# Transposed input and half-depth chunk order in the first head, token halves in the last four chunks of a two-block kernel

## Chip, cores and metric

One core of one Trainium2 chip runs the whole program. The metric is the device time of one execution in microseconds, as the median of three runs. Everything below is about this one core: its matrix engine TensorE (PE; PEld is its weight load), VectorE (DVE), ScalarE (ACT), GpSimd (POOL), and the queue of SyncE (SP), which issues most of the DMAs.

## What is computed

Two blocks in float32 on x with 256 tokens and 2048 channels. What matters here is the beginning of the first block and the end of the second:

```python
h = rms_norm(x, g_norm)              # row scale of each token times a gain per channel
p = h @ w_in                         # q, k, v, z; 8 heads
# per head: rope(q), rope(k), decayed causal q k^T, times v, group norm, times silu(z)
h = x + retention @ w_out
...
e = (p_emb @ w_ple_proj) * sigmoid(x3 @ w_ple_gate)      # 256 x 2048
out = x3 + rms_norm(e, g_ple)
```

Between them lie a pooling layer, a gated delta rule, a long convolution and their projections.

## The kernel before

**Chunks.** Every large weight matrix is cut into chunks of 256 rows by 512 columns (512 KB). There are 900 of them in one DRAM array in the order of use, and they go through a ring of four slots (RING). For each chunk SP loads raw (L332, `chunk`), ACT rounds it into whi (L531, `split_hi`), DVE takes the rest into wlo (L902, `split_lo`), and PE multiplies: `chunk_a` (L1521 to L1523) does, for 2 contraction tiles and 2 token tiles, the three products hi by hi, hi by lo and lo by hi, 12 matmuls with 512 columns each. SP may refill a slot when wlo of the chunk before in it is made (lo_done); ACT may overwrite whi when PE has multiplied that chunk (multiplied); PE waits for lo_done. ACT and DVE run the split of chunk j+4 in turn j of their loops, and each engine takes its instructions strictly in the order of the program: all orders are written out by hand in the five engine programs, with waits on semaphores.

**The first head.** The operand on the other side must stand with channels on the partitions. x is loaded by token in four quarters into H (L335), PE transposes each with 8 matmuls by the identity (`spread`, L1546), ACT multiplies by the gain and rounds into aH (L541), and DVE makes aL (L913). Quarters 0 and 1 are transposed ahead of the first chunk, 2 and 3 after chunks 1 and 3; PE waits for aL (t_lo) ahead of chunks 0, 2, 4 and 6. Head i has 24 chunks: 8 for q and k (PSUM banks 0, 1), 8 for v (2, 3) and 8 for z (4, 5). In between, by chunk number j, stand the row sum of squares of x (ACT after j = 4), rope on DVE (j = 7), its transposes on PE (j = 11), the scores (15), the product with v (19), and the group norm (19, 20). The transposes of head i stand after chunk 1 of the next (`head_tail`). rot (256 KB) and dmask (1536 KB) are loaded through POOL's own queue at L407 and L408, after the first four splits.

**The end.** The last 32 chunks are the gate matrix in four column blocks b of 8 chunks. After the last chunk of each, ACT takes the sigmoid of both token halves (L891, 1024 elements per partition), DVE multiplies it into eb (L1490) and ACT sums the squares (L550). After block 3, DVE totals the squares (L918), POOL makes the row scale of both token tiles with two operations (L413, L415), DVE applies g_ple to the last quarter (L1498) and writes eight results of 128x512 (L1504), quarter by quarter with both tokens, and SP stores each quarter (512 KB, L395) when its two results are there.

Of the kernel before, what the change touches and what calls it, by code (L numbers as in the profile page):

```python
# [93 lines left out]
def build(nc, dram):  # L94
    with ExitStack() as outer:
# [428 lines left out]
        def _(act):  # L524
# [356 lines left out]
            for b in range(4):  # L881
# [6 lines left out]
                done(act, q, K16 - 1)  # L888
                if b:
                    act.wait_ge(es_sb, b)  # L890
                nc.scalar.activation(sgp[:], PS[:, 2 * (b % 2):2 * (b % 2) + 2], ACT.Sigmoid).then_inc(sp_sb, 1)  # L891
                act.wait_ge(es_sb, b + 1)
                squares(M_PLE, b, quarter(eb, b), junk2[:, 1])
# [1182 lines left out]
```

## Time and profile before

| | |
|---|---|
| median of three runs | 2704.01 us (2703.56 to 2704.59) |
| the profiled execution: time | 2705.86 us |
| its span on the core | 2704.2 us |
| TensorE busy | 2666.8 us (99%) |
| VectorE, ScalarE, GpSimd busy | 1703.4, 1235.5, 161.2 us |
| read from and written to HBM | 489.89 MB and 3.16 MB, 182 GB/s over the span |

Durations and start times come from the profiled execution. Its time is 1.66 us above its span and 1.85 us above the median of the runs. Durations of matmuls overlap: the time from one start to the next is the price. Waits of an engine that is not the bottleneck cost nothing.

### The profile page before, as it was taken

The page shows a single profiled execution, that of the slowest core. Times are in us where ns is not written, and L with a number is a line of the kernel's source. Part 1 is how long each engine was busy: PE and PEld are TensorE (multiplying, and loading weights), DVE is VectorE, ACT ScalarE, POOL GpSimd, SP SyncE. Part 2 cuts the span into 40 slices and gives each one's busy share as a digit, 9 for nine tenths or more (in the row PEclk, how much of TensorE's full clock was granted, in tenths as well). Part 3 has the DMA queues.
Part 4 walks back from the last instruction along what each step waited for, and adds up shares of the span by engine and source line. Part 5 has one row for each costly group of instructions (what it writes and reads, how often), then busy time and mean ns, then how long its engine had stood idle before and what let it go on. Part 6 is the DMA issues. An engine that isn't in the chain of part 4 may idle for free.

```text
span 2704.2 us, 38890 instructions
## 1 busy us (share of the span) xinstructions
PE 2666.8 (99%) x14738; PEld 2318.4 (86%) x14738; DVE 1703.4 (63%) x2260; ACT 1235.5 (46%) x1477; POOL 161.2 (6%) x331
## 2 busy tenths in 40 slices
PE   8999999999999999999989999999999999999997
PEld 7888888888888888888879999999998999878886
DVE  5555555554555554555456676675889898776564
ACT  5444444444444444444445545454434444364453
POOL 0000000000000000000001240422000000000000
PEclk9999999999999999999999999999999999999999
DMA  7555555555555555555544555545555555455654
GB/s 250 179 179 179 179 179 175 175 186 187 194 190 189 191 193 188 192 192 203 195 159 156 165 174 155 188 154 166 185 187 195 183 193 191 154 194 191 225 177 139
DMA packets 150030, 495.36 MB, mean 183 GB/s; under 512 B 28496, under 2 KB 29232, under 8 KB 149360
## 3 DMA queue, kind: packets, MB, share of 16 engines
q1 hardware_dynamic: 147376, 482.25, 54.0%
q0 software_dynamic: 2496, 10.87, 1.3%
q8 instruction: 115, 1.88, 0.3%
q14 instruction: 43, 0.35, 0.0%
HBM read 489.89 MB, written 3.16 MB: 182 GB/s over the span
## 4 chain that ended last, share of the span: by engine, by line
PE 95%; DVE 2%; DMA 1%; ACT 1%; issue 0%; SPq 0%; POOL 0%; POOLq 0%; DVEq 0%; ACTq 0%
PE PS L1521 23%; PE PS L1523 23%; PE PS L1522 23%; PE PS L1535 6%; PE PS L1537 6%; PE PS L1538 6%; PE PS L1697 2%; PE PS L1546 1%; DMA raw<-in_stream 1%; PE PS L1704 1%; ACT whi L531 0%; DVE wlo L902 0%; PE PS L1713 0%; PE PS L1591 0%; PE PS L1597 0%
## 5 line engine op out<-in xcount | busy, mean ns | idle before, releaser
L902 DVE TENSOR_TENSOR wlo<-raw,whi 128x1024 fp32r<-128x1024 f32 x900 | 1100.5, 1226 | 948.2 <-ACT whi L531 942.7
L531 ACT CAST whi<-raw 128x1024 fp32r<-128x1024 f32 x900 | 941.3, 1048 | 1363.2 <-PE PS L1523 1023.5
L1521 PE MATMUL PS<-whi,aH 128*128 128x512 f32 x1792 | 702.5, 392 | 4.2 <-DVE wlo L902 1.8
L1522 PE MATMUL PS<-wlo,aH 128*128 128x512 f32 x1792 | 698.1, 390 | 0.0
L1523 PE MATMUL PS<-whi,aL 128*128 128x512 f32 x1792 | 698.0, 390 | 0.0
L1535 PE MATMUL PS<-aH,whi 128*128 128x256 f32 x1536 | 439.6, 286 | 0.1
L1537 PE MATMUL PS<-aL,whi 128*128 128x256 f32 x1536 | 434.8, 283 | 0.0
L1538 PE MATMUL PS<-aH,wlo 128*128 128x256 f32 x1536 | 434.6, 283 | 0.0
L1521 PEld LDWEIGHTS PS<-whi,aH 128*128 128x128 f32 x1792 | 336.9, 188 | 74.7 <-DVE wlo L902 3.1
L1523 PEld LDWEIGHTS PS<-whi,aL 128*128 128x128 f32 x1792 | 336.7, 188 | 70.4
L1522 PEld LDWEIGHTS PS<-wlo,aH 128*128 128x128 f32 x1792 | 337.0, 188 | 68.2
L1535 PEld LDWEIGHTS PS<-aH,whi 128*128 128x128 f32 x1536 | 294.8, 192 | 1.7 <-DVE aL L913 0.5
L1537 PEld LDWEIGHTS PS<-aL,whi 128*128 128x128 f32 x1536 | 295.0, 192 | 0.3
L1538 PEld LDWEIGHTS PS<-aH,wlo 128*128 128x128 f32 x1536 | 294.7, 192 | 0.0
L1521 PE MATMUL PS<-whi,oH 128*128 128x512 f32 x512 | 199.6, 390 | 0.0
L1523 PE MATMUL PS<-whi,oL 128*128 128x512 f32 x512 | 199.2, 389 | 0.0
L1522 PE MATMUL PS<-wlo,oH 128*128 128x512 f32 x512 | 199.2, 389 | 0.0
L1330 DVE SCALAR_TENSOR_TENSOR yl<-up,wl,yl 128x256 f32<-128x256 f32 x464 | 193.3, 478 | 0.0
L1522 PEld LDWEIGHTS PS<-wlo,oH 128*128 128x128 f32 x512 | 96.1, 188 | 19.9
L1521 PEld LDWEIGHTS PS<-whi,oH 128*128 128x128 f32 x512 | 96.1, 188 | 19.8
L1523 PEld LDWEIGHTS PS<-whi,oL 128*128 128x128 f32 x512 | 96.1, 188 | 19.8
L1521 PE MATMUL PS<-whi,oaH 128*128 128x512 f32 x256 | 99.7, 389 | 0.0
(292 smaller groups left out, 2180.7 us busy)
## 6 DMA issues: line engine op xcount, KB each, us to landing
raw<-in_stream SPq DMA_DIRECT2D x900, 512.0 KB, 3.3
H<-in_x SPq DMA_DIRECT2D x4, 512.0 KB, 7.9
pB<-in_pool_b POOLq DMA_DIRECT2D x4, 512.0 KB, 3.9
iT<-diag_in SPq DMA_DIRECT2D x16, 128.0 KB, 2.7
bg<-in_b_gate POOLq DMA_DIRECT2D x8, 256.0 KB, 4.1
out<-eb SPq DMA_DIRECT2D x4, 512.0 KB, 2.9
dmask<-in_dmask POOLq DMA_DIRECT2D x1, 1536.0 KB, 11.0
dT<-cum_rows SPq DMA_DIRECT2D x6, 256.0 KB, 4.4
```

The costliest lines, as they stand in the source:

```text
L531: nc.scalar.copy(whi[:, s], raw[:, s]).then_inc(hi_done, 1)
L902: nc.vector.tensor_tensor(wlo[:, s], raw[:, s], whi[:, s].bitcast(F32), ALU.subtract).then_inc(lo_done, 1)
L1330: nc.vector.scalar_tensor_tensor(out=to, in0=up[:, c, k:k + SEQ], scalar=w, in1=yl[:, c], op0=ALU.mult, op1=ALU.add).then_inc(long_tap[c], 1)
L1521: mm(out, hi[:, kt + k, tok], whi[:, s, k], start=kt + k == 0, stop=False)
L1522: mm(out, hi[:, kt + k, tok], wlo[:, s, k], start=False, stop=False)
L1523: ins = mm(out, lo[:, kt + k, tok], whi[:, s, k], start=False, stop=last and k == KPC - 1)
L1535: mm(half(bank, c), whi[:, s, k, w], aH[:, kt + k], start=kt + k == 0 and c % 2 == 0, stop=False, skip_group_check=True)
L1537: mm(half(bank, c), whi[:, s, k, w], aL[:, kt + k], start=False, stop=False, skip_group_check=True)
L1538: ins = mm(half(bank, c), wlo[:, s, k, w], aH[:, kt + k], start=False, stop=end, skip_group_check=True)
L1546: ins = nc.tensor.transpose(half(bank, c)[:, t * P:(t + 1) * P], src[:, t, c * P:(c + 1) * P], ident)
L1697: ins = mm(PS[rows, bank + n, h * P + at:h * P + at + width], lhsT(t, h), rhs(t, h), start=h == 0, stop=True, skip_group_check=True)
L1704: ins = nc.tensor.transpose(PS[:, bank + t, h * P:(h + 1) * P], src(t, h), ident)
```

## The change

It has three parts and leaves the arithmetic of the 900 chunks in place.

**Head.** The host also hands over x transposed ("xT", channels on partitions), and SP loads it in 8 pieces of 256 KB. ACT and DVE make aH and aL of each piece straight from it, with two operations each, so that PE's 32 transposes and their PSUM evacuations go. The first head's chunks come in another order: the first four of q and k, of v, of z, then the last four of each; pieces 4 to 7 of x are needed from chunk 12 on. The first chunk is loaded and split in two halves. PE runs 16 float32 products of 128 by 128 on zeros first (WARM). H, rot, con and dmask (four parts) follow the chunks 8 to 20 on SP's queue, and nothing of them is on POOL's. In the first head the squares of x stand at j = 10 and 11, rope at 15, its transposes at 18, the scores at 20, the product with v at 23 and the group norm behind the head; the transposes of head 0 come after chunk 3 of head 1.

**Last four chunks.** Their products run for token tile 0 first over all four, then for token tile 1 (`chunk_half`).

**Output chain.** Sigmoid, gating, squares (now on DVE with an accumulator), total and g_ple go by token half. The row scale of tile 0 is POOL's as before, with one column; that of tile 1 is a square root on ACT (with a table load ahead of it) and a reciprocal on DVE. The third result of tile 0 stands ahead of the gated squares of tile 1, the fourth behind them. SP stores eight pieces of 256 KB.

The diff, without the declarations of semaphores and the bodies of `group_stats` and `group_norm`, which are the lines that stood at j = 19 and 20:

```diff
@@ -71,6 +71,7 @@
+WARM = 16
@@ -126,6 +127,7 @@
+xT = sb(s, "xT", [P, 16, SEQ])
@@ -322,8 +325,6 @@
-sp.dma_start(con[:], dram["con"]).then_inc(con_in, 16)
@@ -331,12 +332,33 @@
-for u in range(4):
-    sp.dma_start(H[:, :, u * NB:(u + 1) * NB], x[:, :, u * NB:(u + 1) * NB]).then_inc(x_in[u], 16)
-    if u == 0:
-        sp.dma_start(cols[:], dram["cols"]).then_inc(con_in, 16)
+def piece(u):
+    sp.dma_start(xT[:, 2 * u:2 * u + 2], dram["xT"][:, 2 * u:2 * u + 2]).then_inc(x_in[min(u, 4)], 16)
+def masks(lo, hi):
+    sp.dma_start(dmask[:, lo:hi], dram["dmask"][:, lo:hi]).then_inc(mask_in, 16)
+piece(0)
+sp.dma_start(cols[:], dram["cols"]).then_inc(cols_in, 16)
+sp.dma_start(raw[:, 0, 0], dram["stream"][0][:, 0:NB]).then_inc(first_in, 16)
+sp.dma_start(raw[:, 0, 1], dram["stream"][0][:, NB:]).then_inc(raw_in[0], 16)
+for u in range(1, RING):
+    piece(u)
...
-with sp.Fori(1, (D_AT + 2 * RING) // RING) as i:
+for j in range(RING, 6 * RING):
+    chunk(j // RING, j % RING)
+    if j < 8:
+        piece(j)
+    if 8 <= j < 12:
+        u = j - 8
+        sp.dma_start(H[:, :, u * NB:(u + 1) * NB], x[:, :, u * NB:(u + 1) * NB]).then_inc(x_in[4], 16)
+    if j == 12:
+        sp.dma_start(rot[:], dram["rot"]).then_inc(rot_in, 16)
+    if j == 13:
+        sp.dma_start(con[:], dram["con"]).then_inc(con_in, 16)
+    if j in (14, 16, 18, 20):
+        masks(j - 14, j - 12)
+with sp.Fori(6, (D_AT + 2 * RING) // RING) as i:
@@ -390,11 +412,12 @@
-for u in range(4):
-    sp.wait_ge(out_sb, NT * (u + 1))
-    sp.dma_start(out[:, :, u * NB:(u + 1) * NB], eb[:, :, u * NB:(u + 1) * NB]).then_inc(stored, 16)
-sp.wait_ge(stored, 4 * 16)
+for t in range(NT):
+    for u in range(4):
+        sp.wait_ge(out_sb, 4 * t + u + 1)
+        sp.dma_start(out[:, t, u * NB:(u + 1) * NB], eb[:, t, u * NB:(u + 1) * NB]).then_inc(stored, 16)
+sp.wait_ge(stored, 4 * NT * 16)
@@ -403,16 +426,12 @@
-pool.wait_ge(hi_done, RING)
-pool.dma_start(rot[:], dram["rot"]).then_inc(rot_in, 16)
-pool.dma_start(dmask[:], dram["dmask"]).then_inc(rot_in, 16)
-def row_scale(use):
+def row_scale(use, t=slice(0, NT)):
...
-    nc.gpsimd.tensor_scalar(ms[:, use], ssq[:, use], 1.0 / DM, EPS, ALU.mult, ALU.add).then_inc(row_ms, 1)
+    nc.gpsimd.tensor_scalar(ms[:, use, t], ssq[:, use, t], 1.0 / DM, EPS, ALU.mult, ALU.add).then_inc(row_ms, 1)
...
-    nc.gpsimd.tensor_tensor(rstd[:, use], ms[:, use], mhalf[:, 0:NT], ALU.pow).then_inc(row_rstd, 1)
+    nc.gpsimd.tensor_tensor(rstd[:, use, t], ms[:, use, t], mhalf[:, t], ALU.pow).then_inc(row_rstd, 1)
@@ -517,7 +536,7 @@
-row_scale(M_PLE)
+row_scale(M_PLE, slice(0, 1))
@@ -560,15 +579,20 @@
-act.wait_ge(con_in, 32)
+act.wait_ge(cols_in, 16)
...
-    t_split_hi(T_N1 + u, aH, 4 * u, lambda c: C_RN + 4 * u + c, 6 - 2 * (u % 2))
+    act.wait_ge(x_in[min(u, 4)], 16 if u < 4 else 64)
+    for k in (2 * u, 2 * u + 1):
+        nc.scalar.activation(aH[:, k], xT[:, k], ACT.Copy, scale=cols[:, C_RN + k:C_RN + k + 1]).then_inc(t_hi, 1)
...
-split_hi(0, 0)
-norm1(1)
+act.wait_ge(first_in, 16)
+nc.scalar.copy(whi[:, 0, 0], raw[:, 0, 0]).then_inc(first_hi, 1)
+act.wait_ge(raw_in[0], 16)
+nc.scalar.copy(whi[:, 0, 1], raw[:, 0, 1]).then_inc(hi_done, 1)
...
+    norm1(j)
@@ -579,22 +603,24 @@
-if first and j in (1, 3):
-    norm1((j + 3) // 2)
-if first and j == 4:
-    for b in range(4):
+if first and 4 <= j < 8:
+    norm1(j)
+if first and j == 10:
+    act.wait_ge(x_in[4], 128)
+if first and 10 <= j < 12:
+    for b in (2 * j - 20, 2 * j - 19):
...
-if not first and j == 1:
+if not first and j == (3 if i == 1 else 1):
...
-if j == 11:
+if j == (18 if first else 11):
...
-if j == 15:
+if j == (19 if first else 15):
...
-if j == 16:
+if j == (21 if first else 16):
@@ -885,12 +911,21 @@
+    if b < 3:
...
+act.wait_ge(es_sb, 3)
+for t in range(NT):
+    act.wait_ge(multiplied, q * RING + (RING + K16 - RING + 1 + t))
+    nc.scalar.activation(sgp[:, t], PS[:, 2 + t], ACT.Sigmoid).then_inc(sp_sb, 1)
+nc.scalar.preload_act_table(ACT.Sqrt)
+act.wait_ge(row_sum, M_PLE + 2)
+nc.scalar.activation(ms[:, M_PLE, 1:2], ssq[:, M_PLE, 1:2], ACT.Sqrt, scale=1.0 / DM,
+                     bias=epsilon[:, 0:1]).then_inc(row_ms, 1)
@@ -923,15 +958,21 @@
-dve.wait_ge(con_in, 32)
...
-    t_split_lo(T_N1 + u, aH, aL, 4 * u, lambda c: C_RN + 4 * u + c, 6 - 2 * (u % 2))
+    for k in (2 * u, 2 * u + 1):
+        dve.wait_ge(t_hi, k + 1)
+        nc.vector.scalar_tensor_tensor(out=aL[:, k], in0=xT[:, k], scalar=cols[:, C_RN + k:C_RN + k + 1],
+                                       in1=aH[:, k].bitcast(F32), op0=ALU.mult,
+                                       op1=ALU.subtract).then_inc(t_lo, 1)
+nc.vector.memset(XS[:, 0, 0:P], 0.0).then_inc(warm, 1)
...
-split_lo(0, 0)
-norm1(1)
+dve.wait_ge(first_hi, 1)
+nc.vector.tensor_tensor(wlo[:, 0, 0], raw[:, 0, 0], whi[:, 0, 0].bitcast(F32), ALU.subtract).then_inc(first_lo, 1)
+dve.wait_ge(hi_done, 1)
+nc.vector.tensor_tensor(wlo[:, 0, 1], raw[:, 0, 1], whi[:, 0, 1].bitcast(F32), ALU.subtract).then_inc(lo_done, 1)
...
+    norm1(j)
@@ -951,27 +992,47 @@
+def group_stats(i):
...
+def group_norm(i):
...
-        if first and j in (1, 3):
-            norm1((j + 3) // 2)
-        if first and j == 5:
+        if first and 4 <= j < 8:
+            norm1(j)
+        if first and j == 12:
...
-        if first and j == 6:
+        if first and j == 13:
...
-            dve.wait_ge(rot_in, 32)
+            dve.wait_ge(rot_in, 16)
...
-        if not first and j == 1:
+        if not first and j == (3 if i == 1 else 1):
...
-        if j == 7:
+        if j == (15 if first else 7):
...
-        if j == 15:
+        if j == (20 if first else 15):
+            if first:
+                dve.wait_ge(mask_in, 64)
@@ -983,24 +1044,15 @@
-    if j == 16:
+    if j == (21 if first else 16):
...
-    if j == 19:
...
-    if j == 20:
...
+    if j == (23 if first else 19):
+        group_stats(i)
+    if not first and j == 20:
+        group_norm(i)
+if first:
+    group_norm(i)
@@ -1018,6 +1070,8 @@
+if b == 0:
+    dve.wait_ge(x_in[4], 128)
@@ -1485,43 +1539,87 @@
-row_total(M_PLE)
-nc.vector.tensor_tensor(quarter(eb, 3), quarter(eb, 3),
-                        rple[:, 3 * NB:][:, None, :].to_broadcast([P, NT, NB]), ALU.mult).then_inc(ep_sb, 1)
+def gated_squares(t):
+    piece = quarter(eb, 3)[:, t]
+    dve.wait_ge(sp_sb, 4 + t)
+    nc.vector.tensor_tensor(piece, piece, sgp[:, t], ALU.mult).then_inc(es_sb, 1)
+    dve.wait_ge(es_sb, 4 + t)
+    nc.vector.scalar_tensor_tensor(out=junk2[:, 0, t], in0=piece, scalar=1.0, in1=piece, op0=ALU.mult,
+                                   op1=ALU.mult, accum_out=part[:, M_PLE, t, 3:4]).then_inc(row_sq[M_PLE], 1)
+    dve.wait_ge(row_sq[M_PLE], 7 + t)
+    nc.vector.tensor_reduce(ssq[:, M_PLE, t:t + 1], part[:, M_PLE, t:t + 1], AX.X, ALU.add).then_inc(row_sum, 1)
+def weighted(t):
+    piece = quarter(eb, 3)[:, t]
+    nc.vector.tensor_tensor(piece, piece, rple[:, 3 * NB:], ALU.mult).then_inc(ep_sb, 1)
+def result(t, u):
+    piece = quarter(eb, u)[:, t]
+    nc.vector.scalar_tensor_tensor(out=piece, in0=piece, scalar=rstd[:, M_PLE, t:t + 1], in1=quarter(H, u)[:, t],
+                                   op0=ALU.mult, op1=ALU.add).then_inc(out_sb, 1)
+gated_squares(0)
+weighted(0)
...
-for u in range(4):
-    for t in range(NT):
-        nc.vector.scalar_tensor_tensor(out=quarter(eb, u)[:, t], in0=quarter(eb, u)[:, t],
-                                       scalar=rstd[:, M_PLE, t:t + 1], in1=quarter(H, u)[:, t],
-                                       op0=ALU.mult, op1=ALU.add).then_inc(out_sb, 1)
+result(0, 0)
+result(0, 1)
+result(0, 2)
+gated_squares(1)
+result(0, 3)
+dve.wait_ge(row_ms, M_PLE + 2)
+nc.vector.reciprocal(rstd[:, M_PLE, 1:2], ms[:, M_PLE, 1:2]).then_inc(row_rstd, 1)
+dve.wait_ge(row_rstd, M_PLE + 2)
+for u in range(3):
+    result(1, u)
+weighted(1)
+dve.wait_ge(ep_sb, 5)
+result(1, 3)
...
-def chunk_a(q, j, kt, hi, lo, bank, last):
+def chunk_a(q, j, kt, hi, lo, bank, last, first=False):
...
-    pe.wait_ge(lo_done, q * RING + (RING + j + 1))
+    if first:
+        pe.wait_ge(first_lo, 1)
+    else:
+        pe.wait_ge(lo_done, q * RING + (RING + j + 1))
...
+        if first and k:
+            pe.wait_ge(lo_done, RING + 1)
...
+def chunk_half(q, j, kt, hi, lo, bank, t, last):
+    s = j % RING
+    pe.wait_ge(lo_done, q * RING + (RING + j + 1))
+    out, tok = PS[:, bank + t], slice(t * P, (t + 1) * P)
+    for k in range(KPC):
+        mm(out, hi[:, kt + k, tok], whi[:, s, k], start=kt + k == 0, stop=False)
+        mm(out, hi[:, kt + k, tok], wlo[:, s, k], start=False, stop=False)
+        ins = mm(out, lo[:, kt + k, tok], whi[:, s, k], start=False, stop=last and k == KPC - 1)
+    return ins
@@ -1559,9 +1657,10 @@
-pe.wait_ge(con_in, 32)
-spread(T_N1, 0, H, x_in[0], 16)
-spread(T_N1, 1, H, x_in[1], 16)
+pe.wait_ge(warm, 1)
+for n in range(WARM):
+    mm(PS[:, 7, 0:P], XS[:, 0, 0:P], XS[:, 0, 0:P], start=True, stop=True)
+pe.sem_inc(t_ps, 8)
@@ -1571,14 +1670,15 @@
-if first and j in (0, 2, 4, 6):
-    if j in (2, 4):
-        spread(T_N1, j // 2 + 1, H, x_in[j // 2 + 1], 16)
-    pe.wait_ge(t_lo, (T_N1 + j // 2 + 1) * QT)
-chunk_a(q, j, (j % K16) * KPC, aH, aL, 2 * (j // K16), j % K16 == K16 - 1)
-if not first and j == 1:
+b, k = (j // 4 % 3, j // 12 * 4 + j % 4) if first else (j // K16, j % K16)
+if first and b == 0:
+    pe.wait_ge(t_lo, KPC * (k + 1))
+chunk_a(q, j, k * KPC, aH, aL, 2 * b, k == K16 - 1, first and j == 0)
+if first and j == 11:
+    pe.wait_ge(con_in, 16)
+if not first and j == (3 if i == 1 else 1):
...
-if j == 11:
+if j == (18 if first else 11):
@@ -1590,7 +1690,7 @@
-if j == 15:
+if j == (20 if first else 15):
@@ -1599,7 +1699,7 @@
-if j == 19:
+if j == (23 if first else 19):
@@ -1946,12 +2046,16 @@
-    for j in range(K16):
+    for j in range(K16 if b < 3 else K16 - RING):
...
+for t in range(NT):
+    for j in range(K16 - RING, K16):
+        ins = chunk_half(q, j, j * KPC, aH, aL, 2, t, j == K16 - 1)
+    ins.then_inc(multiplied, 1)
@@ -2009,7 +2113,12 @@
-out += chunks(w, [((h * qk, (h + 1) * qk), (DM + h * qk, DM + (h + 1) * qk)), v + h * NB, v + RET_V + h * NB])
+parts = [chunks(w, [c])[0] for c in (((h * qk, (h + 1) * qk), (DM + h * qk, DM + (h + 1) * qk)), v + h * NB,
+                                     v + RET_V + h * NB)]
+if h == 0:
+    out += [p[n:n + K16 // 2] for n in (0, K16 // 2) for p in parts]
+else:
+    out += parts
@@ -2039,6 +2148,7 @@
+"xT": a["x"][0].T.reshape(16, P, SEQ).transpose(1, 0, 2),
```

## Rows read from the trace of the kernel before

**Rows 1.** The page, busy time of each engine, share, instructions.

```profile
PE 2666.8 (99%) x14738; PEld 2318.4 (86%) x14738; DVE 1703.4 (63%) x2260; ACT 1235.5 (46%) x1477; POOL 161.2 (6%) x331
```

**Rows 2.** Busy time in three stretches: start, next 116 us, end; last columns: clock, DMA share, GB/s.

```profile
0.00:12.00 12.00, 4.05 (x17) 3.65 (x18) 2.93 (x6) 4.76 (x9) 0.35 (x6) 1.00 0.82 282
34.00:150.00 116.00, 116.00 (x530) 96.42 (x529) 67.32 (x80) 52.65 (x66) 3.58 (x6) 1.00 0.55 183
2689.00:2704.20 15.20, 0.54 (x3) 0.11 (x1) 7.91 (x11) 2.36 (x5) 1.79 (x2) 0.67 0.37 138
```

**Rows 3.** Timeline of PE in the first head: start, duration, operation, [idle before, releaser].

```profile
6.13 1.97 PE L1546 MATMUL PS<-con,H 128*128 128x128 f32 x8 [6.13 <-DMA cols<-in_cols]
9.92 1.97 PE L1546 MATMUL PS<-con,H 128*128 128x128 f32 x8 [1.82 <-DMA H<-in_x]
11.54 0.78 PE L1521 MATMUL PS<-whi,aH 128*128 128x512 f32 x1
...
15.79 0.40 PE L1521 MATMUL PS<-whi,aH 128*128 128x512 f32 x1
...
18.53 1.04 PE L1546 MATMUL PS<-con,H 128*128 128x128 f32 x8
...
33.08 0.19 PEld L1521 LDWEIGHTS PS<-whi,aH 128*128 128x128 f32 x1 [2.15 <-DVE aL L913]
...
61.78 0.38 PE L1599 MATMUL PS<-qkT 128*128 128x128 f32 x2
```

**Rows 4.** Timeline of ACT, DVE and SP's queue in the first 30 us.

```profile
6.12 37.90 SPq L332 DMA_DIRECT2D raw<-in_stream  x13
7.35 1.63 ACT L541 ACTIVATE aH<-PS,cols 128x256 fp32r<-128x256 f32 x4 [5.21 <-PE PS L1546]
8.29 1.66 DVE L913 SCALAR_TENSOR_TENSOR aL<-PS,cols,aH 128x256 fp32r<-128x256 f32 x4 [8.29 <-ACT aH L541]
...
16.43 1.05 ACT L531 CAST whi<-raw 128x1024 fp32r<-128x1024 f32 x1 [1.57 <-DMA raw<-in_stream]
...
17.51 2.48 DVE L902 TENSOR_TENSOR wlo<-raw,whi 128x1024 fp32r<-128x1024 f32 x2 [1.39 <-ACT whi L531]
...
29.14 1.05 ACT L531 CAST whi<-raw 128x1024 fp32r<-128x1024 f32 x1 [5.70 <-DMA raw<-in_stream]
```

**Rows 5.** What the DMAs moved up to 8 us and from 8 to 30 us.

```profile
0.00:8.00 8.00, 1.87 (x8) 1.57 (x8) 0.00 (x0) 1.94 (x3) 0.35 (x6) 1.00 0.73 233
8.00:30.00 22.00, 20.18 (x92) 16.98 (x92) 13.47 (x19) 12.09 (x19) 1.28 (x2) 1.00 0.96 353
```

**Rows 6.** DMA issues: engine, count, KB each, us from issue to landing.

```profile
con<-in_con SPq DMA_DIRECT2D x1, 256.0 KB, 2.7
```

**Rows 7.** Timeline of the end: last split, then the chain behind the last matmul.

```profile
2679.83 1.23 DVE L902 TENSOR_TENSOR wlo<-raw,whi 128x1024 fp32r<-128x1024 f32 x1 [1.49 <-ACT whi L531]
...
2689.57 1.02 ACT L891 ACTIVATE sgp<-PS 128x1024 f32<-128x1024 f32 x1 [9.78 <-PE PS L1523]
2690.63 1.22 DVE L1490 TENSOR_TENSOR eb<-eb,sgp 128x1024 f32<-128x1024 f32 x1 [9.57 <-ACT sgp L891]
...
2693.50 1.09 POOL L413 TENSOR_SCALAR ms<-ssq 128x2 f32<-128x2 f32 x1 [102.55 <-DVE ssq L918]
...
2695.41 5.39 DVE L1504 SCALAR_TENSOR_TENSOR eb<-eb,rstd,H 128x512 f32<-128x512 f32 x8 [0.86 <-POOL rstd L415]
2696.85 4.35 SPq L395 DMA_DIRECT2D out<-eb  x4
```

**Rows 8.** Groups by shape, whole span: count, busy us, mean ns of one, idle before.

```profile
L952 DVE TENSOR_TENSOR roped<-rt 128x512 f32<-128x512 f32 x16 | 11.1, 692 | 0.6
L777 ACT ACT_TABLE_LOAD x4 | 5.1, 1283 | 0.1
L550 ACT ACTIVATE XS<-H 128x512 f32<-128x512 f32 x8 | 4.9, 636 | 0.0
L1219 DVE RECIPROCAL rse<-se 128x8 f32<-128x8 f32 x4 | 0.8, 203 | 0.1
```

More of the change, by code:

```diff
@@ L246, in build @@
         block = outer.enter_context(nc.Block())
-        con_in, rot_in = sem("con_in"), sem("rot_in")
-        x_in = [sem(f"x_in{n}") for n in range(4)]
+        con_in, cols_in, rot_in, mask_in, first_in, first_hi, first_lo = (
+            sem(n) for n in "con_in cols_in rot_in mask_in first_in first_hi first_lo".split())
+        x_in = [sem(f"x_in{n}") for n in range(5)]
         raw_in = [sem(f"raw_in{n}") for n in range(RING)]
@@ L259, in build @@
         rot_scaled, fn_t, both_done = sem("rot_scaled"), sem("fn_t"), sem("both_done")
-        const_set = sem("const_set")
+        const_set, warm = sem("const_set"), sem("warm")
         h_out = sem("h_out")
@@ L887, in _ @@
                         norm_x3((j + 3) // 2)
[L888 to L893, printed above, removed]
+                if b < 3:
+                    done(act, q, K16 - 1)
+                    if b:
+                        act.wait_ge(es_sb, b)
+                    nc.scalar.activation(sgp[:], PS[:, 2 * (b % 2):2 * (b % 2) + 2], ACT.Sigmoid).then_inc(sp_sb, 1)
+                    act.wait_ge(es_sb, b + 1)
+                    squares(M_PLE, b, quarter(eb, b), junk2[:, 1])
+            act.wait_ge(es_sb, 3)
[6 more added lines that the diff above has]
+                                 bias=epsilon[:, 0:1]).then_inc(row_ms, 1)
         @block.vector
@@ L952, in rope @@
                     nc.vector.tensor_tensor(roped[:, :, :, n], rt[:, 0], rt[:, 1], op).then_inc(rope_done, 1)
+            def group_stats(i):
+                dve.wait_ge(o_ps, i + 1)
+                for t in range(NT):
+                    nc.vector.bn_stats(bst[:, t], PS[:, 6 + t]).then_inc(bst_done, 1)
+                dve.wait_ge(bst_done, i * (2 * NT) + NT)
+                nc.vector.memset(carrier[:], 0.0)
+                for t in range(NT):
+                    nc.vector.bn_aggr(mv[:, t], bst[:, t]).then_inc(bst_done, 1)
+            def group_norm(i):
+                dve.wait_ge(rrs_done, i * 2 + 2)
+                dve.wait_ge(bst_done, i * (2 * NT) + 2 * NT)
+                for t in range(NT):
+                    nc.vector.tensor_scalar(oR[:, t], PS[:, 6 + t], mv[:, t, 0:1], rrs[:, t:t + 1],
+                                            ALU.subtract, ALU.mult).then_inc(on_sb, 1)
             def head(i, first):
@@ L985, in head @@
                         ins.then_inc(sT_sb, 1)
-                    if j == 16:
+                    if j == (21 if first else 16):
                         dve.wait_ge(v_sb, i * 2 + 2)
                         nc.vector.tensor_tensor(sTL[:], sT, sTH[:].bitcast(F32), ALU.subtract).then_inc(sT_sb, 1)
-                    if j == 19:
-                        dve.wait_ge(o_ps, i + 1)
-                        for t in range(NT):
-                            nc.vector.bn_stats(bst[:, t], PS[:, 6 + t]).then_inc(bst_done, 1)
-                        dve.wait_ge(bst_done, i * (2 * NT) + NT)
-                        nc.vector.memset(carrier[:], 0.0)
-                        for t in range(NT):
-                            nc.vector.bn_aggr(mv[:, t], bst[:, t]).then_inc(bst_done, 1)
-                    if j == 20:
-                        dve.wait_ge(rrs_done, i * 2 + 2)
-                        dve.wait_ge(bst_done, i * (2 * NT) + 2 * NT)
-                        for t in range(NT):
-                            nc.vector.tensor_scalar(oR[:, t], PS[:, 6 + t], mv[:, t, 0:1], rrs[:, t:t + 1],
-                                                    ALU.subtract, ALU.mult).then_inc(on_sb, 1)
+                    if j == (23 if first else 19):
[4 more added lines that the diff above has]
+                    group_norm(i)
                 dve.wait_ge(z_sb, i + 1)
@@ L1487, in _ @@
                         norm_x3((j + 3) // 2)
-                dve.wait_ge(sp_sb, b + 1)
-                dve.wait_ge(eb_sb, 4)
-                nc.vector.tensor_tensor(quarter(eb, b), quarter(eb, b), sgp[:], ALU.mult).then_inc(es_sb, 1)
                 if b < 3:
+                    dve.wait_ge(sp_sb, b + 1)
+                    dve.wait_ge(eb_sb, 4)
+                    nc.vector.tensor_tensor(quarter(eb, b), quarter(eb, b), sgp[:], ALU.mult).then_inc(es_sb, 1)
                     dve.wait_ge(row_sq[M_PLE], NT * (b + 1))
@@ L1500, in _ @@
+            weighted(0)
             dve.wait_ge(row_rstd, M_PLE + 1)
             dve.wait_ge(ep_sb, 4)
-            for u in range(4):
-                for t in range(NT):
-                    nc.vector.scalar_tensor_tensor(out=quarter(eb, u)[:, t], in0=quarter(eb, u)[:, t],
-                                                   scalar=rstd[:, M_PLE, t:t + 1], in1=quarter(H, u)[:, t],
-                                                   op0=ALU.mult, op1=ALU.add).then_inc(out_sb, 1)
+            result(0, 0)
@@ L1954, in _ @@
                     chunk_a(q, j, j * KPC, aH, aL, 2 * (b % 2), j == K16 - 1)
+            for t in range(NT):
+                for j in range(K16 - RING, K16):
+                    ins = chunk_half(q, j, j * KPC, aH, aL, 2, t, j == K16 - 1)
+                ins.then_inc(multiplied, 1)
 def constants():
```

## The prediction

> **What bounds it now.** I read the busy times first: TensorE works 2666.8 of the span's 2704.2 us, so only 37.4 us are idle, and no edit here removes work of the 900 chunks [rows 1]. Then the same by stretches: of the idle time 7.95 us lie in the first 12 us and 14.66 us in the last 15.2 us, while the next 116 us behind the start have none [rows 2]. The change can win only at these ends, and must not open a gap in the full stretch.
>
> The timeline of PE in the head names four losses [rows 3]. PE's first work waits for cols until 6.13, the second quarter's transposes for H until 9.92, and chunk 0 starts at 11.54. It lasts until 15.79, 4.25 us, where chunk 1 takes 2.74 us (15.79 to 18.53), my price of a chunk. Transposes stand between chunks (8 of them 1.04 us, about 0.8 from start to start). PE then idles about 1.9 us ahead of chunk 6, which starts at 33.08: it waits for aL, which stands in ACT's order behind a split whose raw landed only at 29.14 after 5.70 us of waiting [rows 4]. Against six chunks without a gap (16.4 us) the head spends 5.1 us extra behind 11.54.
>
> The timeline of the end is one chain [rows 7]: sigmoid at 2689.57, gating at 2690.63, squares, POOL at 2693.50, results from 2695.41 to 2700.80 (8 in 5.39 us, 0.67 each), end at 2704.2, 3.4 us behind the last result.
>
> **The change, head.** A DMA lands later than its bytes are moved. 1.86 MB are moved by 8 us (8 times 233 GB/s), from about 2 us on, so 0.31 MB per us, and then 0.353 MB per us [rows 5]. cols (0.87 MB with all ahead of it, moved at 4.8) lets PE go at 6.13, H's second quarter (1.92 MB, at 8.2) at 9.92 [rows 3], chunk 3 (4.54 MB, at 15.6; issued at 6.12) at 16.43 [rows 4]: a lag of 0.8 to 1.7 us; I take 1.5.
> - Chunk 0. Piece 0 and cols are 0.35 MB, so moved at 3.1 and landed by 4.6; 256 KB alone lands 2.7 us after its issue [rows 6]. ACT's two operations to DVE's start take 0.94 us (7.35 to 8.29), DVE's two 0.83 (half of 1.66) [rows 4]. The half of raw (0.61 MB) lands at 5.6; its rounding takes half of 1.05 and its rest half of 1.24: first_lo at 6.9. The other half is 0.9 us behind, ahead of its first use.
> - WARM. A 128x128 float32 product costs about 0.22 us (two instructions in 0.38, overlapped) [rows 3], 16 of them 3.5 us, at half pace 7.0. They need only a memset, so they start near 1.2 and end between 4.7 and 8.2. The clock column of rows 2 says 1.00 from the start, yet eight transposes took 1.97 us at 6.13 and 1.04 at 18.53 [rows 3]: the array stood at the lower of its two levels, 1.2 GHz against 2.4, until within chunk 0, whose extra 1.5 us are seven matmuls at 0.44 instead of 0.23, after transposes and matmuls in an unbroken row from 9.92. The products are such a row too; I take that they turn on the way and are done by 7.0. Chunk 0 runs 7.0 to 9.7 at full pace.
> - Chunk 1. Its raw makes 1.66 MB, moved at 7.4, landed at 8.9; landing to wlo ready is 2.3 us (16.43 to 17.51, plus 1.24) [rows 4]. It starts at 11.2: a new wait of 1.5 us that I count. Chunks 2 (2.44 MB, ready 13.4) and 3 (3.23 MB, ready 15.7) come ahead of 13.9 and 16.7. The order of first halves makes this possible: four chunks need no x beyond pieces 0 to 3, and twelve no more.
> - Chunk 6 then starts at 11.2 + 5 x 2.74 = 24.9 instead of 33.08: **8.2 us** won. What stands in the rest of head 0 on PE (rope's transposes, scores, product with v) is moved, not changed, and costs the same.
>
> What was hidden and must stay so. SP carries x in both layouts, rot, con and dmask behind the chunks; POOL's queue loses two DMAs. con is asked for after chunk 11, at 41.3; all up to it is 12.15 MB, moved at 8 + 10.29 / 0.353 = 37.2, landed at 38.7: margin 2.6 us. Chunk 12 (11.10 MB) has 3.3 us. ACT comes to its wait for H at 39.7, H lands at 34.2. Then eight squares (0.64 each [rows 8]) in two groups with the splits 14 to 16, DVE's total, POOL's 1.91 us (2693.50 to 2695.41 [rows 7]) and rot put the row scale at 50.8. Rope starts behind split 19 at 54.6 and takes 6 x 0.69 [rows 8]: done at 58.7, and PE asks at 60.5. That is the tightest cover, 1.8 us; if it is gone, PE waits for DVE there. Group norm behind the head delays DVE's split of chunk 28, with over 3 us to spare, since four chunks are ready in the ring. dmask's last part is issued when split 16 is done, near 48, and wanted after chunk 20 and the scores, near 67. All these I cost at nothing.
>
> **The change, end.** The order by token halves is free if the last wlo comes in time: it is done at 2681.06 [rows 7], and the fourth chunk's first half starts at 2689.57 - 10.96 + 4.1 = 2682.7. Tile 0 is ready at 2689.57 - 5.48 = 2684.1. Sigmoid 0.64 (as a 512-element ACT operation [rows 8]), gating 0.69, squares 0.8 (0.75 as a single result, with the accumulator between 0 and 0.2 more), total 0.16: POOL starts at 2686.5 and DVE has the scale at 2688.45; g_ple of tile 0 hides behind POOL. Three results to 2690.45. The second sigmoid ended at 2690.2, so DVE goes straight on: gating, squares, total to 2692.1, fourth result to 2692.8. The square root (from 2692.15, a small operation of some 0.25) hides behind the fourth result. Reciprocal 0.2 [rows 8], three results 2.0, g_ple 0.69, last result 0.75: 2696.45. 256 KB in 2.7 us [rows 6], at most the present 3.4: end at 2699.15, **5.05 us** won, 4.3 to 5.5 with these bounds.
>
> The table for the square root is loaded after the second sigmoid: 1.28 us [rows 8], done at 2691.5, before the total. The Trainium skill, "ScalarE: Activation LUTs", section "What ACT_TABLE_LOAD costs", puts such a load at about 2.7 us with its drain; by that the root would end near 2693.1 and the sum would be 0.4 us less, but the four loads of rows 8 took 1.28 us each, with the next operation right behind.
>
> **Sum.** 8.2 + 5.05 = 13.25 us. The profiled execution would go from 2705.86 to 2692.6, and the median, 1.85 lower, from 2704.01 to **2690.8 us**, 0.49% less. Some 0.2% (5.4 us) is what a measurement of this kernel can tell from no change.
>
> **Rivals.**
> - *The DMAs fall behind in the first head.* Against: 353 GB/s held for 22 us at a share of 0.96 [rows 5]. For: the mix has more 2 KB rows, and the first 12 us moved 282 GB/s at a share of 0.82 [rows 2]. At 282, con lands at 8 + 36.5 + 1.5 = 46.0, 4.7 us late: 2695.5. From 324 GB/s down it costs something.
> - *The warm-up doesn't raise the clock.* Products at half pace end at 8.2, and chunk 0 takes its 4.25 us or up to 5.2: 12.4 to 13.4 instead of 11.2, so 2692.0 to 2693.0. Half of it hides in the wait for chunk 1; for it speaks that the present transposes with their gap did not raise it by 11.54.
> - *The end is shorter won*: the new DVE steps each wait for the one before (0.2 us more each for six of them) and the last store takes 3.4: 2692.7.
> - *Slower.* One mechanism: PE's wait for con (and ACT's for H) on SP's in-order queue, if these loads crawl. At the 183 GB/s that the queue moves in the later stretch [rows 2], though there it isn't asked for more, con lands at 65.7, 24.4 us late: 2715. It decides against the change from 228 GB/s down, and by over 0.2% from 204. No loaded stretch of the trace is that slow.
> - *The change does less than it says*: if chunk 0 can't start before about 11, as when cols or the split of the halves still comes late, the wait before chunk 1 goes, chunk 6 starts at 27.4, and the head wins 2.5 less: 2693.3.
>
> **Chances.** Forecast, within 1.5 us: 0.58. DMAs late by up to 5 us 0.13, clock 0.11, end 0.08, late start 0.04: all faster. Gain eaten down to 0.2% by a stall of 8 us or more: 0.03. Slower 0.03. The range: below, a lag of 0.8 (0.7 us), the end's 0.5 and 1 us of spread, 2688.5; above, to the late DMAs, 2695.7.
>
> **What would show it.** PE's first chunk at 7.0 in steps of 0.23 us, products of zeros turning from 0.44 to 0.22 on the way, a gap of 1.5 us ahead of chunk 1 released by DVE's wlo and by raw behind it, then no idle time of PE until head 2; no transposes by con before 60 us; rope ending about 1.8 us ahead of PE. At the end: sigmoids 5.5 us apart, three results before the second gating, the root inside the fourth result, 14.6 us from last matmul to end shrunk to 9.6. It would be wrong if PE waits for con, for rope, or for raw of chunks 8 to 13, if the first matmuls of chunk 0 go at half pace, or if SP's last store lands over 3 us behind the last result.

## The result and the profile after

The changed kernel takes 2692.78 us as the median of six runs (2691.23 to 2693.99), the kernel before 2703.97 us in six (2702.60 to 2705.11): a ratio of 0.9959, with a 95% interval of 0.9946 to 0.9972, so 11.2 us less. The forecast was 2690.8. The profiled execution took 2693.67 us with a span of 2690.8, which is 13.4 us shorter than the span before.

The page of the changed kernel, busy time of each engine, beside [rows 1]:

```profile
PE 2665.1 (99%) x14738; PEld 2317.3 (86%) x14738; DVE 1705.6 (63%) x2270; ACT 1242.4 (46%) x1477; POOL 160.8 (6%) x329
```

TensorE runs as many instructions as before and is busy 1.7 us less. The span lost idle time above all: 37.4 us before, 25.7 now. Two timelines show where. The head of the changed kernel, PE and ACT (start, duration, operation, [idle before, releaser]):

```profile
1.46 5.73 PE L1662 MATMUL PS<-XS 128*128 128x128 f32 x32 [1.46 <-DVE XS L968]
5.64 0.62 ACT L591 CAST whi<-raw 128x512 fp32r<-128x512 f32 x1 [0.74 <-DMA raw<-in_stream]
7.13 0.47 PE L1608 MATMUL PS<-whi,aH 128*128 128x512 f32 x1
...
8.44 0.62 ACT L593 CAST whi<-raw 128x512 fp32r<-128x512 f32 x1 [2.17 <-DMA raw<-in_stream]
...
9.84 0.50 PE L1608 MATMUL PS<-whi,aH 128*128 128x512 f32 x1 [1.08 <-DVE wlo L973]
10.32 1.05 ACT L550 CAST whi<-raw 128x1024 fp32r<-128x1024 f32 x1 [0.33 <-DMA raw<-in_stream]
...
12.78 0.47 PE L1608 MATMUL PS<-whi,aH 128*128 128x512 f32 x1 [1.29 <-DVE wlo L937]
...
15.62 0.39 PE L1608 MATMUL PS<-whi,aH 128*128 128x512 f32 x1
...
26.50 0.39 PE L1608 MATMUL PS<-whi,aH 128*128 128x512 f32 x1
```

Read it by starts. Chunk 0 begins at 7.13 at full pace, where before it was 11.54 at half pace [rows 3]. Two waits follow, both for data: 1.08 us for the second half of chunk 0 (its raw landed at 8.44) and 1.29 us for chunk 1 (raw at 10.32). From 15.62 on the chunks stand 2.72 us apart, and chunk 6 starts at 26.50 instead of 33.08: **6.6 us** from the head.

The end, the same view (POOL with one column; the first sigmoid is tile 0's, the second tile 1's):

```profile
2676.35 0.60 ACT L924 ACTIVATE sgp<-PS 128x512 f32<-128x512 f32 x1 [4.39 <-PE PS L1621]
2678.69 0.56 POOL L432 TENSOR_SCALAR ms<-ssq 128x1 f32<-128x1 f32 x1 [95.58 <-DVE ssq L1560]
2679.33 0.55 POOL L434 TENSOR_TENSOR rstd<-ms,mhalf 128x1 f32<-128x1 f32 x1
2679.92 2.08 DVE L1569 SCALAR_TENSOR_TENSOR eb<-eb,rstd,H 128x512 f32<-128x512 f32 x3 [0.72 <-POOL rstd L434]
2681.73 0.60 ACT L924 ACTIVATE sgp<-PS 128x512 f32<-128x512 f32 x1 [4.78 <-PE PS L1621]
2682.34 1.28 ACT L925 ACT_TABLE_LOAD   x1
2682.36 0.69 DVE L1555 TENSOR_TENSOR eb<-eb,sgp 128x512 f32<-128x512 f32 x1 [0.36 <-ACT sgp L924]
...
2683.89 0.74 DVE L1569 SCALAR_TENSOR_TENSOR eb<-eb,rstd,H 128x512 f32<-128x512 f32 x1
2684.01 0.30 ACT L927 ACTIVATE ms<-ssq,epsilon 128x1 f32<-128x1 f32 x1 [0.38 <-DVE ssq L1560]
2684.55 0.16 DVE L1582 RECIPROCAL rstd<-ms 128x1 f32<-128x1 f32 x1
2684.74 2.08 DVE L1569 SCALAR_TENSOR_TENSOR eb<-eb,rstd,H 128x512 f32<-128x512 f32 x3
...
2687.45 0.75 DVE L1569 SCALAR_TENSOR_TENSOR eb<-eb,rstd,H 128x512 f32<-128x512 f32 x1
```

From the last sigmoid to the end of the span it was 14.6 us (2689.57 to 2704.2 [rows 7]) and is 9.1 (2681.73 to 2690.8): **5.6 us**. Only tile 1 is left behind the last matmul, its root (2684.01 to 2684.31) lies inside the fourth result of tile 0, and the last store ends 2.6 us behind the last result, 3.4 before. The remaining 1.2 of the 13.4 us lie between, at two places that the change doesn't touch: 0.8 near 1400 us and 0.4 near 2369 us. They are taken up again behind the experiments.

### The profile page after: what moved, and what is told of

It reads as the page before. It is cut to its first block, busy times and chain, and to the rows that moved or that the text cites. A ratio compares the mean times of both kernels' runs of the same rounds, so it can differ in the third digit from the quotient of the medians.

```text
span 2690.8 us, 38846 instructions
## 1 busy us (share of the span) xinstructions
PE 2665.1 (99%) x14738; PEld 2317.3 (86%) x14738; DVE 1705.6 (63%) x2270; ACT 1242.4 (46%) x1477; POOL 160.8 (6%) x329
## 4 chain that ended last, share of the span: by engine, by line
PE 96%; DVE 2%; ACT 1%; issue 0%; DMA 0%; POOL 0%; SPq 0%; ACTq 0%; POOLq 0%; DVEq 0%
PE PS L1608 23%; PE PS L1610 23%; PE PS L1609 23%; PE PS L1633 7%; PE PS L1635 6%; PE PS L1636 6%; PE PS L1797 2%; PE PS L1644 1%; PE PS L1804 1%; ACT whi L550 0%; DVE wlo L937 0%; PE PS L1813 0%; DMA raw<-in_stream 0%; PE PS L1691 0%; PE PS L1697 0%
## 5 line engine op out<-in xcount | busy, mean ns | idle before, releaser
L1608 PE MATMUL PS<-whi,aH 128*128 128x512 f32 x1776 | 695.5, 392 | 4.4 <-DVE wlo L937 2.7
```

Of the source, the lines that this page charges most:

```text
L1608: mm(out, hi[:, kt + k, tok], whi[:, s, k], start=kt + k == 0, stop=False)
```

## The experiments

All share the question how the 11 to 13 us divide, and which of the change's parts carry them. Line numbers shift with each edit. "End" below is the time from the start of the last matmul to the end of the span: 15.05 before, 9.50 in the change. The expectations of tail_only, gain_cover and two_ahead count from the second sigmoid instead, which starts 0.43 us later, so that their 9.1 is the 9.50 here. "Rope mark" is the start of rope's transposes on PE, 61.86 in the change, which shows how late the head of an execution is.

### The change again, and its two ends alone

**after_again** is the changed kernel. **head_only** puts the last chunks, the output chain and the stores back, **tail_only** the head; of each the core of the diff against the changed kernel:

```diff
 # head_only
-                for j in range(K16 if b < 3 else K16 - RING):
+                for j in range(K16):
-            row_scale(M_PLE, slice(0, 1))
+            row_scale(M_PLE)
 # tail_only
-            for n in range(WARM):
-                mm(PS[:, 7, 0:P], XS[:, 0, 0:P], XS[:, 0, 0:P], start=True, stop=True)
+            spread(T_N1, 0, H, x_in[0], 16)
+            spread(T_N1, 1, H, x_in[1], 16)
```

> The head of the change with the end of before. Theory A (the two ends are independent and add up): about 6.6 us faster than before by the span, chunk 6 at 26.5 us, and the end takes 14.6 us from the last matmul again. Rival: the heads' loads or the new order disturb something later, then less than 5.5 us.

> The end of the change with the head of before. Theory A: 5.5 us faster (14.65 us to 9.1 us from the last matmul to the end), chunk 6 at 33.1 us as before. Rival (the halves cost TensorE something in the last four chunks): under 5 us.

> The changed kernel once more, for its size: the two profiled spans differ by 13.4 us (6.6 head, 1.2 in the middle, 5.6 end), the medians by 11.2 us. Theory A (the profiled execution of before was a long one, by some 1.5 us, and the 1.2 us in the middle are chance): the medians differ by 11.5 to 12.5 us and the step of 0.8 us near 1390 to 1450 us is not in every profile. Theory B (the gain is the 13.3 us of the prediction and six runs were too few): 13 us or more.

Beside 2704.67 of before (21 runs) they took 2698.75 (11 runs; ratio 0.9978, 0.9969 to 0.9987), 2699.07 (11; 0.9980, 0.9971 to 0.9989) and 2691.93 (5; 0.9954, 0.9940 to 0.9967). The parts win 5.9 and 5.6 us, 11.5 together; the whole wins 12.7, between the two theories of its expectation. Both parts are real, and they add up within the intervals (2.4 us each way for a part, 3.5 for the whole). The end of tail_only is 9.48, of head_only 15.2: the end's gain is whole without the head's.

The head of tail_only is that of the kernel before, and yet its chunk 6 does not start at 33.08:

```profile
31.35 0.50 PE L1559 MATMUL PS<-whi,aH 128*128 128x512 f32 x1 [0.57 <-DVE aL L923]
```

The idle time that the prediction put at about 1.9 us stands in the same view of the kernel before as 1.73, and here it is 0.57:

```profile
33.08 0.50 PE L1521 MATMUL PS<-whi,aH 128*128 128x512 f32 x1 [1.73 <-DVE aL L913]
```

And PE in the head of after_again, with a window (columns as in [rows 2]) of the stretch behind the wait:

```profile
10.27 0.40 PE L1610 MATMUL PS<-whi,aL 128*128 128x512 f32 x1
13.03 0.47 PE L1608 MATMUL PS<-whi,aH 128*128 128x512 f32 x1 [2.36 <-DVE wlo L937]
13.34 0.39 PE L1609 MATMUL PS<-wlo,aH 128*128 128x512 f32 x1
...
13.82 0.63 PE L1608 MATMUL PS<-whi,aH 128*128 128x512 f32 x1
14.25 0.63 PE L1609 MATMUL PS<-wlo,aH 128*128 128x512 f32 x1
...
17.20 0.39 PE L1610 MATMUL PS<-whi,aL 128*128 128x512 f32 x1
17.44 0.40 PE L1608 MATMUL PS<-whi,aH 128*128 128x512 f32 x1
...
13.80:17.20 3.40, 3.40 (x9) 2.64 (x8) 3.35 (x5) 2.69 (x4) 0.00 (x0) 0.51 1.00 369
```

Chunk 0 runs without a gap here (7.64 to 10.5) and then PE waits 2.36 us in one piece. Soon after, matmuls stand 0.43 us apart, not 0.23, and the granted clock is 0.51: the array is at the lower of its two levels, 1.2 GHz against 2.4, until within the last two of the chunk. Chunk 1 takes 4.41 us (13.03 to 17.44) instead of 2.84: 1.6 us lost that no step of the prediction has. Its rope mark is 63.72.

### Is a part of the head worth nothing?

**whole_first** loads and splits the first chunk whole; **no_warm** leaves the 16 products of zeros out; **k_outer** asks for each piece of x later, by running the first twelve chunks with the contraction outermost (q and k, v, z of one piece, then of the next), so that the raws of chunks 1 and 2 stand ahead of piece 1.

```diff
 # whole_first
-            sp.dma_start(raw[:, 0, 0], dram["stream"][0][:, 0:NB]).then_inc(first_in, 16)
-            sp.dma_start(raw[:, 0, 1], dram["stream"][0][:, NB:]).then_inc(raw_in[0], 16)
+            chunk(0, 0)
 # no_warm
-WARM = 16
+WARM = 0
 # k_outer
-            for u in range(1, RING):
-                piece(u)
-                chunk(0, u)
+            chunk(0, 1)
+            chunk(0, 2)
+            piece(1)
+            chunk(0, 3)
+            piece(2)
...
-                    b, k = (j // 4 % 3, j // 12 * 4 + j % 4) if first else (j // K16, j % K16)
+                    b, k = ((j % 3, j // 3) if j < 12 else (j // 4 % 3, j // 12 * 4 + j % 4)) if first else (j // K16, j % K16)
...
```

> The changed kernel with chunk 0 loaded in one piece of 4 KB rows instead of two of 2 KB rows; its rounding and rest stay in halves. Theory A (the first microseconds are bound by the rate of 2 KB rows, and chunk 1's landing, not chunk 0's, sets the start): chunk 0 starts later, near 8.5 us, but chunk 1's raw lands 0.3 to 0.8 us sooner and chunk 6 starts at 25.8 to 26.5 us, so 0 to 0.8 us faster than the change. Rival (the halves are worth their early start): chunk 6 starts 1 us or more later than 26.5 us.

> The changed kernel without the products of zeros. Theory A (chunk 0 and part of chunk 1 then run at half pace, 0.43 us from matmul to matmul; the wait for chunk 1's raw hides part): chunk 0's two halves take 2.6 us each instead of 1.4, it ends near 12.5, and the half pace reaches into chunk 1; chunk 6 starts 1 to 3 us later than 26.5. Rival B (the waits hide it all): chunk 6 within 0.4 us of 26.5.

> The changed kernel with its first twelve chunks ordered by contraction: one chunk each of q and k, of v and of z for each pair of channel tiles, so that a piece of x is needed only every third chunk; piece 1 of x is loaded behind chunk 2. Theory A (the bytes ahead of a chunk, and a lag, set the waits of the first four chunks): 1.40 MB instead of 1.66 stand ahead of chunk 1 and 1.92 instead of 2.44 ahead of chunk 2, so chunk 1 starts 0.6 to 1.1 us sooner than 12.8 and chunk 6 at 25.3 to 26.0 instead of 26.5; 0.5 to 1.1 us faster than the change, at the edge of what the timing tells, so the start of chunk 6 decides. Rival B (the second half of chunk 0's raw and fixed latencies set it): chunk 6 within 0.3 us of 26.5.

whole_first took 2692.42 (5 runs; ratio 0.9956, 0.9942 to 0.9969, beside 2704.67). Chunk 0 starts at 8.18, 1.05 later than 7.13, and chunk 1 at 12.88, where the change has 12.78: the halves give chunk 0 a start that chunk 1's wait for its raw takes back. Neither theory of its expectation held: the split of chunk 1's raw starts at 10.43, no sooner than 10.32, and chunk 6 at 26.60. no_warm took 2692.64 (5; 0.9952, 0.9938 to 0.9965, beside 2704.63). Its PE rows:

```profile
7.22 0.76 PE L1608 MATMUL PS<-whi,aH 128*128 128x512 f32 x1 [7.22 <-DVE wlo L971]
7.78 0.63 PE L1609 MATMUL PS<-wlo,aH 128*128 128x512 f32 x1
...
11.08 0.39 PE L1608 MATMUL PS<-whi,aH 128*128 128x512 f32 x1
...
12.50 0.47 PE L1608 MATMUL PS<-whi,aH 128*128 128x512 f32 x1 [0.57 <-DVE wlo L937]
```

Chunk 0 runs nearly to its end at half pace, and chunk 1 still starts at 12.50: the slow pace fills the wait, and chunk 6 starts at 26.22. Both experiments say the same: **what bounds the first 13 us is the landing of chunk 1's raw**, and neither of the two means that hurry chunk 0 brought chunk 1 forward.

k_outer acts on that bound: chunk 1's raw is split from 9.12 instead of 10.32, chunk 1 starts at 11.48, chunk 6 at 25.23, the rope mark is 60.60. The bound is itself a draw: in the eight executions with the change's order of loads and the products, that split starts between 9.32 and 10.89, in the mean at 10.27; k_outer's order gave 9.12 and, in both_best, 9.49. Its median is 2690.92 (5; 0.9946, 0.9933 to 0.9960), 1.0 us under after_again and 1.9 under the change's first median (the medians of before beside them are within 0.7). The earlier landing is in both traces; that it is worth 1.3 us on every run is not shown, since the changed order drew a rope mark of 60.83 once too (in two_ahead), and intervals this wide do not settle it.

### The order at the end

**gain_cover** sets the second half's gating behind all four results of tile 0 and g_ple of tile 1 ahead of the reciprocal, under the root; **two_ahead** takes the third result back behind the gated squares; **pool_scale** gives tile 1's row scale to POOL, without root and table load.

```diff
 # gain_cover
-            gated_squares(1)
             result(0, 3)
+            gated_squares(1)
+            weighted(1)
...
-            weighted(1)
 # two_ahead
-            result(0, 2)
             gated_squares(1)
+            result(0, 2)
 # pool_scale
+            pool.wait_ge(row_sum, M_PLE + 2)
...
-            nc.scalar.preload_act_table(ACT.Sqrt)
```

> The changed kernel with all four results of tile 0 ahead of the second gating, and the multiplication by g_ple of tile 1 where the fourth result stood, so that it covers the square root, and then four results in a row. Theory A (DVE is the bound from the second sigmoid on; 0.36 us of idle time ahead of the second gating is filled by part of the fourth result): from the last matmul to the end 8.6 to 8.8 us instead of 9.1. Rival B (DVE is not the bound, the last store or the square root is): 9.0 us or more.

> The changed kernel with only two results of tile 0 ahead of the gated squares of tile 1 and two behind. Theory A (the third result fills time in which DVE would wait for the second sigmoid, and otherwise lies on the path): the end is 0.6 to 0.7 us longer, 9.7 to 9.8 us from the last matmul. Rival B (the order of the results doesn't matter): 9.1 us.

> The changed kernel with the row scale of tile 1 made by GpSimd like that of tile 0, without the table load, the square root and the reciprocal. GpSimd's two operations took 0.56 and 0.55 us for tile 0, 1.48 from DVE's total to DVE's next start, where root and reciprocal took 0.76 us beside the fourth result. Theory A (GpSimd's path is longer than the result that covers it): the end is 0.5 to 0.8 us longer, 10.0 to 10.3 from the last matmul's start against 9.5. Rival B (it hides): 9.4 to 9.6.

One run each, so the trace speaks: 2692.49, 2692.59 and 2695.09 us, with ends of 9.14, 10.17 and 10.13 against 9.50. That is 0.36 won, 0.67 lost (one result, 0.67, no longer fills the wait for the second sigmoid) and 0.63 lost. Each of the three came out as its first theory had it. In the trace of pool_scale POOL's chain stands open, as DVE waits for it:

```profile
2685.83 0.62 POOL L541 TENSOR_SCALAR ms<-ssq 128x1 f32<-128x1 f32 x1 [4.18 <-DVE ssq L1560]
2686.53 0.55 POOL L543 TENSOR_TENSOR rstd<-ms,mhalf 128x1 f32<-128x1 f32 x1
2687.12 2.08 DVE L1569 SCALAR_TENSOR_TENSOR eb<-eb,rstd,H 128x512 f32<-128x512 f32 x3 [0.72 <-POOL rstd L543]
```

Most of the rest of pool_scale's longer time is its head: a wait of 2.21 us ahead of chunk 1, half pace behind it, rope mark 64.03.

### The covers, the spread of before, and a better version

**double_h** loads x by token twice (2.1 MB more on SP's queue, the second copy unread); **before_again** is the kernel before; **both_best** joins k_outer and gain_cover.

```diff
 # double_h
                     sp.dma_start(H[:, :, u * NB:(u + 1) * NB], x[:, :, u * NB:(u + 1) * NB]).then_inc(x_in[4], 16)
+                    sp.dma_start(mx_spare[:, :, u * NB:(u + 1) * NB], x[:, :, u * NB:(u + 1) * NB]).then_inc(x_in[4], 16)
...
-                        act.wait_ge(x_in[4], 128)
+                        act.wait_ge(x_in[4], 192)
```

> The changed kernel with x by token loaded twice (the second time into a spare tile): 2.1 MB more on SP's queue behind chunks 8 to 11, 5.3 us at 400 GB/s. It prices the cover of the first head's loads. Theory A (the splits of chunks 8 to 14 come 3.5 to 4 us ahead of TensorE, and rope is asked for under 2 us after it is done): TensorE waits 1.5 to 4 us in all between chunk 8 and rope's transposes, most of it for a split or for con, and the span is longer by that. Rival B (there is more slack than that): no wait of TensorE between chunk 4 and chunk 19.

> The kernel before once more, for its trace: in the profile read before the prediction, chunk 6 started at 33.08 us, and with the end of the change it was 31.35 with the same head. Theory A (raw of chunk 7 lands by chance between 27.5 and 29.2, so the profiled head was 1 to 2 us on the long side): chunk 6 starts between 31.2 and 33.1 and rope's transposes at 47.6 to 49.6. Rival (33.1 is the rule and the end's change shortened the head): 33.0 or later.

> The order by contraction in the first head together with the four results ahead and g_ple as the cover of the square root. Theory A (both parts add up): 1.0 to 1.6 us faster than the change, about 2690.5 us, 9.1 us from the last matmul's start to the end, chunk 1 at or ahead of 11.5 us. Rival: one gain eats the other, then no less than the order by contraction alone.

double_h, 2694.52: the split of chunk 12 moves from 36.63 to 40.95, and PE waits for nothing between chunk 2 and rope: its rival, and not its theory of a wait of 1.5 to 4 us, is what the trace shows. Its head itself is 1.8 us later (wait of 2.10, half pace, rope mark 63.65), which leaves of chunk 12's cover 1.3 us of 3.9. With the head of the first profile nothing would be left, as the split came 4.3 us later: the cover of 3.9 us is worth about these 2.1 MB and no more. The stretch from 14 to 45 us of it, by windows (length, busy time of PE, PEld, DVE, ACT, POOL with counts, clock, DMA share, GB/s):

```profile
14.00:45.00 31.00, 31.00 (x131) 25.49 (x130) 17.94 (x22) 15.28 (x21) 0.00 (x0) 0.94 1.02 374
```

before_again, 2704.16 with a span of 2702.5: chunk 6 at 32.09, rope's transposes at 48.55, against 49.58 in the profile of before and 47.81 in tail_only. One head, three places, 1.8 us apart.

both_best took 2690.73 (5 runs; 0.9950, 0.9936 to 0.9963, beside 2704.49), with an end of 9.11 and the rope mark at 60.95; chunk 1 starts at 11.85, later than the 11.5 expected. Both gains show in the trace; its median is 1.2 us under after_again's and 0.2 under k_outer's, too little to call it the fastest by the clock alone.

## Why the prediction was right, and where it was not

The sign, the two places and the range held; the size was 2.0 us short of the forecast, outside the 1.5 us that it gave itself. It said 13.25 us from the sum and 11.2 were measured by the medians. By its own steps:

| step | forecast | changed kernel |
|---|---|---|
| chunk 0 starts, full pace | 7.0 | 7.13, full |
| products of zeros done | 7.0 | 7.1 |
| second half of chunk 0 | no wait | wait 1.08 |
| chunk 1: raw landed, start | 8.9, 11.2 | 10.32, 12.78 |
| chunk 6 | 24.9 | 26.50 |
| chunk 12, cover | 3.3 | 3.9 |
| rope done ahead of PE | 1.8 | 1.6 |
| end won | 5.05 | 5.55 |

- **Head: the term that was mis-sized, 8.2.** In the profiled pair it is 6.6, over the draws less. Two parts: *Landing of chunk 1's raw*, 1.4 us late (in the windows of the changed kernel below, 7 x 173 GB/s are 1.21 MB by 7 us): the 1.66 MB were moved at 7 + 0.45/0.376 = 8.2 instead of 7.4, as the rate of 0.31 MB per us came from the profile of the old head, and they landed 2.1 us behind that, not 1.5. The rate was a fast draw as well: in the first 7 us that profile moved 222 GB/s, tail_only 209 and before_again 188, with the same head, and the eight traces of the change's order 163 to 186. *The reference*: the 33.08 of the profile was the latest of three draws of the same head (33.08, 32.09, 31.35, mean 32.2), and the forecast took its whole idle time ahead of chunk 6 as something to win.
- **A loss not foreseen: half pace behind the wait for chunk 1.** The rival on the clock asked whether the products raise it; they did. What was missed is that the wait that the prediction itself put behind chunk 0 can let it fall again. It did in three of eight executions with this order of loads and the products (after_again, double_h, pool_scale), after waits of 2.36, 2.10 and 2.21 us; it did not after 1.02 to 1.73, the last in whole_first. Their rope marks are 63.65 to 64.03, the others' 60.83 to 61.96. The mean over all eight is 62.4, 0.5 behind the profile's 61.86, so chunk 6 stands at about 27.0 in the mean, and the head wins 32.2 - 27.0 = 5.2 us against the mean of before. With 5.55 from the end this makes 10.7, beside 11.2 to 12.7 by the medians; head_only alone gave 5.9.
- **End: right, 0.5 too careful.** From POOL's start to DVE's first result it took 1.23 us (2678.69 to 2679.92) instead of 1.91, since the operations had one column: 0.56 and 0.55. Of these 0.68 only 0.25 count, since DVE then waits 0.36 us for the second sigmoid: the forecast has DVE's second gating 0.88 us behind the start of that sigmoid, the trace 0.63. The squares and the total took 0.12 less, the store's tail was 2.6 (forecast 2.7), and single rows make up the last hundredths. The order was priced rightly: two_ahead and pool_scale lost what a result (0.67) and POOL's chain are worth.
- **The table load.** It took 1.28 us (L925), as the rows of before had it, and was over at 2683.62; the root began at 2684.01, released by DVE's total, so it didn't wait for the load. The Trainium skill, "ScalarE: Activation LUTs", section "What ACT_TABLE_LOAD costs", puts a load with its drain at about 2.7 us; an estimate from that would put its end at about 2685.04 (2682.34 plus 2.7), 1.03 behind the root's actual start. With the length of the load itself, which that section has as about 1283 ns, the trace agrees; that such a switch takes about 2.7 us with a drain the trace does not show. The durations of the rows were the right ones to take.
- **Covers at no cost: right.** PE waited neither for con, H, rope nor a later raw in any of the eight traces, nor in the three with other starts (no_warm, k_outer, both_best). The stretch from 14 to 40 us shows why: 373 GB/s, above the 353 assumed. double_h shows how much more would have fitted.

Three windows of the changed kernel, columns as above:

```profile
0.00:7.00 7.00, 5.54 (x32) 5.54 (x32) 1.74 (x4) 2.81 (x4) 0.35 (x6) 1.00 0.65 173
7.00:14.00 7.00, 4.63 (x19) 3.14 (x18) 4.08 (x7) 5.13 (x9) 0.00 (x0) 1.00 1.00 376
14.00:40.00 26.00, 26.00 (x116) 21.53 (x115) 17.02 (x22) 14.99 (x20) 0.00 (x0) 1.00 1.00 373
```

Of the rivals, "the end is shorter won", "late start" (chunk 0 at 7.13) and "slower" fell. "The DMAs fall behind" fell where it was placed, at con, and held where it was not, in the first 10 us: there 1.21 MB had been moved by 7 us, where the forecast had 5 x 0.31 = 1.55. That the two medians of the change, 2692.78 and 2691.93, differ by 0.9 us is left open; draws of the head with and without half pace would do it, but how often each comes was seen in profiled executions alone. The 1.2 us in the middle are for the most part a draw. The 0.8 near 1400: from chunk 6 to the product of con and kqv that waits for dT (1450.40 before, 1442.94 in the change), the profile of before takes 1417.32 us and the change 1416.44. But before_again takes 1416.55, and two_ahead, with the changed head, 1417.32: both lengths come with either head. The 0.4 near 2369 is a wait of PE for wlo, 1.10 before and 0.72 in the change; it is 1.08 to 1.21 in the three traces of the old head and 0.28 to 1.13 in those of the new. From chunk 6 to the last matmul the means are 2655.53 us (three traces) and 2654.95 (eight), which brings the 10.7 to 11.3.

## What to carry over

At a start, find the load that lands last for a full stream and order the queue for it; hurrying the first product buys only a longer wait behind it, and in three executions here the clock fell behind such a wait. An idle time of under 2 us ahead of a load can be a draw: look at a second execution before you count it as won. At an end, cut the last operand's chain by halves so that its results fill each other's waits, and price each order from single rows: here that was good to half a microsecond.
